# A two-layer decoder step on one core: page transfers moved to SyncE's queue, convolution rounds begun ahead of the first key step, the layer norm's root and reciprocal moved forward

## The edit

All page transfers of the attention but the first two pairs are issued by SyncE, in a new function, between the loads of the output weights. On TensorE, convolution rounds stand ahead of key steps, the prompt probabilities' turns come after the last scores, and the second sum of the layer norm before the token turns. ScalarE takes its root between the first and the second key-token copy, and VectorE its reciprocal and scaling ahead of the pool's output.

```diff
-MIX_ORDER = (... + ["att_s"] * 2 + ["att_k"] * 4 + ["att_pt"] * 2 + ["att_k"] * 2 + ["tok"] * 3 + ...)
+MIX_ORDER = (... + ["att_s"] * 2 + ["att_k"] * 6 + ["att_pt"] * 2 + ["tok"] * 3 + ...)
...
+            def cached_pages(L, first, end):
+                for n in range(first, end):
+                    numbers = page_numbers(sp, n)
+                    b = n - SAMPLES
+                    if b < 2:
+                        sp.wait_ge(acc_ready, passed(L, 0, TURNS["att_k"][n - 2]))
+                    elif b < 4:
+                        sp.wait_ge(score_done, L * (2 * SAMPLES) + SAMPLES)
+                    else:
+                        sp.wait_ge(v_used, L * (2 * SAMPLES) + b - 4 + 1)
+                    sp.sem_inc(sp_passed, 1)
+                    load_pages(sp, L, n, numbers)
...
-                square(L, "wout", a["w_out"], range(4))
+                for n in range(2):
+                    load(L, 0, UNITS["wout"] + n, by_cols[L, n])
...
+                cached_pages(L, 2, 3)
+                load(L, 0, UNITS["wout"] + 2, by_cols[L, 2])
+                cached_pages(L, 3, 2 * SAMPLES)
+                load(L, 0, UNITS["wout"] + 3, by_cols[L, 3])
...
-                for b in (2, 3, 6, 7):                       # GpSimd
-                    numbers = page_numbers(pool, b)
...
-                    load_pages(pool, L, SAMPLES + b, numbers)
...
                 def att_keys(b):                             # ScalarE
-                    act.wait_ge(pages_landed, 16)
-                    numbers = page_numbers(act, b + 2)
                     if b >= 2:
                         act.wait_ge(score_done, L * 16 + b - 1)
                     act.wait_ge(acc_ready, passed(L, 0, t))
                     copy(att_kt[...], G[...]).then_inc(kt_whole, 1)
-                    load_pages(act, L, b + 2, numbers)
                     act.drain()
                     act.wait_ge(acc_free, passed(L, 0, t - 1))
                     act.sem_inc(acc_free, 1)
...
-                for c in range(3):
+                key_tokens(0)
                 act.wait_ge(ln_var, L + 1)
                 act.activation(norm_r[:, :], M[:, STAT, 0:T], ACT.Sqrt, ...).then_inc(ln_root, 1)
+                key_tokens(1)
+                key_tokens(2)
...
-                for b in (4, 5):
-                    numbers = page_numbers(act, b)
...
-                    load_pages(act, L, SAMPLES + b, numbers)
...
                 tokens_free(2)                               # VectorE
+                dve.wait_ge(ln_root, L + 1)
+                dve.reciprocal(norm_r[:, :], norm_r[:, :])
+                for c in range(2):
+                    last = stt(conv_acc[:, c, :], conv_acc[:, c, :], par(L, "conv_ln_g", c), norm_r[:, :], ALU.mult, ALU.mult)
+                last.then_inc(ln_out, 1)
                 pair = acc(L, TURNS["pool"][0])
...
                 free(dve.tensor_copy(pstate[0:CBUF, 1, :], pair[0:CBUF, 1, 256:512]))
-                dve.wait_ge(ln_root, L + 1)
-                dve.reciprocal(norm_r[:, :], norm_r[:, :])
...
-                att_keys(0)                                  # TensorE
                 conv_taps(0, 0, 4)
+                att_keys(0)
+                conv_taps(0, 4, 8)
                 att_keys(1)
-                conv_taps(0, 4, 8)
+                conv_taps(1, 0, 4)
                 att_keys(2)
-                conv_taps(1, 0, 4)
+                conv_taps(1, 4, 8).then_inc(conv_summed, 1)
                 att_keys(3)
-                conv_taps(1, 4, 8).then_inc(conv_summed, 1)
+                att_keys(4)
+                <first sum of the layer norm>
+                att_keys(5)
+                att_scores(SAMPLES - 2)
+                <scores of the new tokens>
+                att_scores(SAMPLES - 1)
                 <turns of the prompt probabilities>
-                att_keys(4)
-                att_keys(5)
-                <first sum of the layer norm, scores of the new tokens, the last two att_scores>
+                <second sum of the layer norm>
                 tokens(0)
                 tokens(1)
-                <second sum of the layer norm>
```

More of the change, by code:

```diff
@@ L88 @@
 CX_ORDER += ["mkt", "mkt", "cx_s", "cx_s", "cx_pt", "cx_pt", "cx_o", "cx_o"]
-MIX_ORDER = (["state_in"] + ["win"] * 2 + ["q"] * 2 + ["win", "win", "att_k", "win", "att_k"] + ["att_s"] * 2 + ["att_k"] * 4
-             + ["att_pt"] * 2 + ["att_k"] * 2 + ["tok"] * 3 + ["pool", "state_out"] + ["att_o"] * 2 + ["pw"])
+MIX_ORDER = (["state_in"] + ["win"] * 2 + ["q"] * 2 + ["win", "win", "att_k", "win", "att_k"] + ["att_s"] * 2 + ["att_k"] * 6
+             + ["att_pt"] * 2 + ["tok"] * 3 + ["pool", "state_out"] + ["att_o"] * 2 + ["pw"])
 WIN_UNITS = (("cols", 1), ("cols", 2), ("q", 0), ("q", 1), ("k", 0), ("k", 1), ("cols", 0), ("cols", 7), ("cols", 8))
@@ L305, in trunk_kernel @@
         glu_done, shifted_landed, conv_summed = sem("glu_done"), sem("shifted_landed"), sem("conv_summed")
-        act_landed = [sem(f"act_landed{i}") for i in range(2)]
+        page_landed = [sem(f"page_landed{i}") for i in range(4)]
         s_rows_out = sem("s_rows_out")
-        kt_whole, act_passed, dve_passed = sem("kt_whole"), sem("act_passed"), sem("dve_passed")
+        kt_whole, dve_passed = sem("kt_whole"), sem("dve_passed")
         gate_in = sem("gate_in")
@@ L475, in kv_slot, with by_sp @@
             return n % 2 + (2 if n >= SAMPLES and n % 4 >= 2 else 0)
-        def by_act(mem, n):
-            return not mem and (2 <= n < SAMPLES + 2 or n in (SAMPLES + 4, SAMPLES + 5))
+        def by_sp(mem, n):
+            return not mem and n >= 2
         def kv_sem(mem, n):
-            return act_landed[n % 2] if by_act(mem, n) else kv_landed[kv_slot(n)]
+            return page_landed[kv_slot(n)] if by_sp(mem, n) else kv_landed[kv_slot(n)]
         def kv_value(L, mem, n):
@@ L607, in _ @@
                 win(L)
-                square(L, "wout", a["w_out"], range(4))
+                by_cols = a["w_out"].rearrange("l (k p) (m c) -> l m p k c", p=P, c=256)
+                for n in range(2):
+                    load(L, 0, UNITS["wout"] + n, by_cols[L, n])
+                if L == 0:
+                    sp.wait_ge(pages_landed, 16)
+                cached_pages(L, 2, 3)
+                load(L, 0, UNITS["wout"] + 2, by_cols[L, 2])
+                cached_pages(L, 3, 2 * SAMPLES)
+                load(L, 0, UNITS["wout"] + 3, by_cols[L, 3])
                 square(L, "cq", a["w_cq"], range(4))
@@ L723, in _ @@
                 pool.sem_inc(pooled, 1)
-                for b in (2, 3, 6, 7):
-                    numbers = page_numbers(pool, b)
[L726 to L730, removed]
-                    load_pages(pool, L, SAMPLES + b, numbers)
                 pool.wait_ge(acc_free, passed(L, 0, TURNS["state_out"][0]))
@@ L858, in att_keys @@
                     t = TURNS["att_k"][b]
-                    act.wait_ge(pages_landed, 16)
-                    numbers = page_numbers(act, b + 2)
                     if b >= 2:
                         act.wait_ge(score_done, L * 16 + b - 1)
-                        act.sem_inc(act_passed, 1)
                     act.wait_ge(acc_ready, passed(L, 0, t))
-                    act.sem_inc(act_passed, 1)
                     copy(att_kt[:, b % 2, :, :].rearrange("p h c -> p (h c)"), G[:, t % 2, :, :].rearrange("p e c -> p (e c)")).then_inc(kt_whole, 1)
-                    load_pages(act, L, b + 2, numbers)
                     act.drain()
@@ L901, in _, with key_tokens @@
                     if n == 8:
-                        for b in range(6):
+                        for b in range(SAMPLES):
                             att_keys(b)
[L904 to L916, removed]
+                            if b in (2, 4):
+                                prompt_exp(b - 2)
+                                prompt_exp(b - 1)
+                            if b == 4:
+                                act.wait_ge(conv_summed, L + 1)
+                                for c in range(2):
+                                    last = act.activation(conv_acc[:, c, 0:SEQ], M[:, CONV_SUMS[c], 0:SEQ], ACT.Identity, bias=par(L, "conv_dw_b", c))
+                                last.then_inc(conv_done, 1)
                 act.wait_ge(ln_centred, L + 1)
                 act.activation(conv_sq[:, :, :], conv_acc[:, :, :], ACT.Square).then_inc(ln_sq, 1)
+                for j in range(2):
+                    t = TURNS["att_pt"][j]
+                    act.wait_ge(acc_ready, passed(L, 0, t))
+                    copy(probs_t[:, 2 * j:2 * j + 2, :], G[:, t % 2, :, 0:384]).then_inc(acc_free, 1)
                 act.wait_ge(s_bias, L * 2 + 1)
                 act.activation(sprobs[:, :], sprobs[:, :], ACT.Exp, bias=sm(5), scale=DH ** -0.5, accum_out=sm(6)).then_inc(s_exp, 1)
-                for c in range(3):
+                def key_tokens(c):
                     n = P if c < 2 else TS
@@ L932, in _ @@
```

(37 more changed lines are left out.)

## The computation

```python
def mixer_groups(h, pos0, pool_buf, conv_buf, past_k, past_v, p):
    z = h @ p['w_in']
    y_pool, new_pool = pool_mix(z[..., :c1], pool_buf, pos0, p['pool_w'], p['pool_scale'])
    y_conv, new_conv = conv_mix(z[..., c1:c2], z[..., c2:c3], conv_buf, ...)
    q = partial_rope(rms_norm(...)); k = partial_rope(rms_norm(...)); v = ...
    k_all = jnp.concatenate([past_k, k], axis=1)     # samples: 256 cached keys each
    v_all = jnp.concatenate([past_v, v], axis=1)
    y_att = moba_attend(q, k_all, v_all, pos0)       # here: causal softmax attention
    y = jnp.concatenate([y_pool, y_conv, y_att], axis=-1) @ p['w_out']

def conv_mix(a, gate, buf, ...):
    h = a * jax.nn.sigmoid(gate)
    y = <depthwise convolution, 31 taps>(concatenate([buf, h])) + dw_b
    y = jax.nn.silu(layer_norm(y, ln_g, ln_b))
    return y @ pw_w + pw_b, ext[:, -CONV_BUF:]

past_k = cache_att_k[l][page_table]    # 2 pages of 128 tokens for each of 8 samples; 4 heads of 128
past_v = cache_att_v[l][page_table]
```

## Where the time went without the edit

| | before |
|---|---|
| median of 3 runs | 1470.45 us |
| the profiled execution's own time | 1470.24 us |
| its span in the profile | 1468.6 us |
| TensorE busy | 1422.3 us (97% of the span) |
| VectorE busy | 889.4 us (61%) |
| ScalarE busy | 601.9 us (41%) |
| GpSimd busy | 144.3 us (10%) |
| SyncE's queue: 204.46 MB | 46.4% of the 16 DMA engines' span |
| GpSimd's queue: 49.04 MB | 9.4% |
| ScalarE's queue: 11.71 MB | 2.6% |

### One profiled run, no edit

One profiled execution on the slowest core, in us unless ns is written; L12 is line 12 of the kernel. 1 busy time (PEld: TensorE's weight loads), 2 busy tenths in 40 slices (PEclk: granted clock), 3 DMA queues, 4 the chain that ended last, 5 costly groups with the idle time before them and its releaser, 6 DMA issues. The chain is left out here.

```text
span 1468.6 us, 28408 instructions
## 1 busy us (share of the span) xinstructions
PE 1422.3 (97%) x11160; PEld 1341.5 (91%) x11160; DVE 889.4 (61%) x1229; ACT 601.9 (41%) x858; POOL 144.3 (10%) x185
## 2 busy tenths in 40 slices
PE   5999999999999999999999999989999999999998
PEld 5999999968977799999999999989688779999998
DVE  5766657546756566665456664566466565766643
ACT  4333434444553343333343333343545433433332
POOL 4000001532010120000000000044110110000000
PEclk8999999999999999999999999999999999999999
DMA  9655544557467676664466555444575776555552
GB/s 263 174 163 159 171 158 151 176 166 244 161 233 267 231 195 172 171 171 158 136 166 171 167 161 173 158 147 158 176 248 172 269 255 203 161 159 159 161 178 92
DMA packets 301835, 266.40 MB, mean 181 GB/s; under 512 B 8126, under 2 KB 271860, under 8 KB 301718
## 3 DMA queue, kind: packets, MB, share of 16 engines
q1 hardware_dynamic: 280338, 204.46, 46.4%
q0 software_dynamic: 14160, 49.04, 9.4%
q10 hardware_dynamic: 7252, 11.71, 2.6%
HBM read 254.88 MB, written 8.56 MB: 179 GB/s over the span
## 5 line engine op out<-in xcount | busy, mean ns | idle before, releaser
L1034 DVE TENSOR_TENSOR w_lo<-raw_weights,w_hi 128x1024 fp32r<-128x1024 f32 (+2 forms) x404 | 464.0, 1191 | 152.3 <-ACT w_hi L770 151.3
L1510 PE MATMUL pairs<-h_hi,w_hi 128*128 128x288 f32 x1760 | 522.4, 297 | 14.5 <-DVE h_lo L1037 6.9
L1510 PE MATMUL pairs<-h_lo,w_hi 128*128 128x288 f32 x1760 | 522.5, 297 | 0.0
L1510 PE MATMUL pairs<-h_hi,w_lo 128*128 128x288 f32 x1760 | 520.1, 296 | 0.0
L770 ACT ACTIVATE w_hi<-raw_weights 128x1024 fp32r<-128x1024 f32 (+2 forms) x404 | 383.2, 998 | 281.0 <-PE pairs L1510 224.5
L1510 PEld LDWEIGHTS pairs<-h_hi,w_hi 128*128 128x128 f32 x1760 | 332.7, 189 | 18.2 <-issue 10.7
L1510 PEld LDWEIGHTS pairs<-h_lo,w_hi 128*128 128x128 f32 x1760 | 332.5, 189 | 0.5
L1510 PEld LDWEIGHTS pairs<-h_hi,w_lo 128*128 128x128 f32 x1760 | 332.4, 189 | 0.0
L1510 PE MATMUL pairs<-g_lo,w_hi 128*128 128x288 f32 x704 | 208.3, 296 | 0.0
L1510 PE MATMUL pairs<-g_hi,w_lo 128*128 128x288 f32 x704 | 207.4, 295 | 0.0
L1510 PE MATMUL pairs<-g_hi,w_hi 128*128 128x288 f32 x704 | 207.2, 294 | 0.0
(11 more groups left out here) (286 smaller groups left out, 1519.0 us busy)
## 6 DMA issues: line engine op xcount, KB each, us to landing
raw_weights<-in_w_ffn_in SPq DMA_DIRECT2D x176, 512.0 KB
raw_weights<-in_w_ffn_out SPq DMA_DIRECT2D x32, 1024.0 KB
raw_weights<-in_w_in SPq DMA_DIRECT2D x18, 1024.0 KB
mem_kv<-in_cache_mem_k POOLq DMA_DIRECT2D x16, 1024.0 KB, 5.4
raw_weights<-in_w_ckv SPq DMA_DIRECT2D x16, 1024.0 KB
raw_weights<-in_w_ffn_out SPq DMA_DIRECT2D x16, 768.0 KB
raw_weights<-in_w_out SPq DMA_DIRECT2D x8, 1024.0 KB
raw_weights<-in_w_cq SPq DMA_DIRECT2D x8, 1024.0 KB
```

The costliest lines, as they stand in the source:

```text
L1034: return dve.tensor_tensor(out, in0, in1, op)
L1510: return pe.matmul(out, lhsT, rhs, start=start, stop=stop, **kw)
```

## Forecast, written ahead of the run

TensorE, busy for 1422.3 of 1468.6 us, was taken as the bound. Waits were to give 2 us a layer, 4 us in all, and the clock 1 us; the forecast was 1465.5 us, within 1460 to 1471.

## On the chip

The kernel now needs 0.68% more time.

| | before | after |
|---|---|---|
| median (range, runs) | 1469.43 us (1465.98 to 1471.72, 5) | 1478.51 us (1478.32 to 1479.84, 5) |
| ratio after to before | | 1.0068 (95% interval 1.0056 to 1.0080) |
| profiled execution, its span | 1470.24 us, 1468.6 us | 1479.71 us, 1477.8 us |
| SyncE's queue | 204.46 MB, 46.4% | 219.14 MB, 49.3% |
| ScalarE's queue | 11.71 MB, 2.6% | 1.22 MB, 0.3% |

A forecast was written before the change was run, and what follows sets the result against it.

The forecast's parts named there:

- the sum: Both mixers: 2 us a layer from four waits, 4 us in all, and 1 us for layer 0's low clock.
- the strongest way to a slower end: Pages share SyncE's queue, last issued serially: 4 us wait a layer, low clock in both, near 1477 us; slower by over 0.5%: 0.07.
- four waits: TensorE's waits in layer 0's touched part, 1.15, 0.60, 0.55 and 2.65 us; 2 us a layer counted as won.
- The wait before the prompt scores: 1.15 us, ended by ScalarE handing on the buffer after a copy and two page issues; without issues about 0.4 us go.
- The 0.60 us before the key turns: TensorE's wait in layer 0, claimed to be filled by the convolution round, which now stands ahead.
- The 0.55 us before the last scores: TensorE's wait for ScalarE's copy, claimed to go because the copy no longer queues behind issues and number loads.
- The 2.65 us before the pointwise product: Wait for VectorE's first attention output pair, behind reciprocal and scaling; claimed mostly split over earlier turns, 0.5 us counted.
- a third of a chance of winning the 3 us of layer 0 back: Low clock after the pointwise wait cost layer 0 about 3 us; it may not return, a third counted, 1 us.

The follow-up runs named there:

- the kernel with pages in time: The changed kernel with page numbers of the last four value pairs read ahead and GpSimd's output writes held until the last value page is used: 1465.79 us, ratio 0.9965.

## Afterwards

### Why the prediction was wrong

**The main cause.** The kernel is 9 us slower (1478.51 against 1469.43 us) because the last two pairs of value pages come late: in the profile TensorE waits 4.45 us for them in layer 0 and 5.10 us in layer 1, and in both layers a stretch at the low clock follows. With only these two pairs put back on GpSimd the kernel took 1467.26 us. They are late for two reasons. SyncE handles the last four pairs one after the other, and reads two page numbers, waits and issues two transfers for each, where ScalarE and GpSimd had worked side by side; and GpSimd, freed of the pages, sends its output writes ahead of these two pairs or beside them, where it used to issue both pairs before the writes. In layer 0 the first of the two pairs went out among the writes, from 343.2 us, and its pages took 5.4 and 6.3 us to land; the second went out only from 347.1 us and took 3.3 and 3.6 us. Mending one reason leaves the other: reading the page numbers ahead alone left 1475.45 us, holding the writes until the pages were used alone 1472.07 us, both together 1465.79 us, where the kernel before took 1470.66 us beside the first two and 1470.80 us beside the last.

**The step that failed** is that the sum had no term for the arrival of the value pages. The prediction moved TensorE's end forward and took the transfers to be in time; pages on one shared queue, issued one after the other, with 4 us of waiting a layer and a low clock in both layers, stood there only as the strongest way to a slower end, at about 1477 us, with a chance of 0.07 for slower by over half a per cent. That is what happened, to within 2 us. The profile before held the warning: ScalarE took 3.6 us to issue two pairs beside GpSimd, so four pairs in one row take about twice that, from the first release at about 337 us to 344 or later, and a page landed in 3.5 us (median of this tile before). That makes about 348 us, while the sum itself moved TensorE's start on the last two pairs from 349.96 us to between 345 and 348, depending on the clock. Of the two dangers it named, the queue shared with the weights and the issue one after the other, the first did not show: with the other twelve pairs left on SyncE's queue the kernel took 1467.26 us. The writes set free it did not name.

**Freed work collides.** The prediction did not ask what GpSimd would do without its pages. Its writes now start at 341.3 us, when two pairs are still to be issued. Before they started at 342.2 us; with the new order and all pages put back on ScalarE and GpSimd, at 344.4 us. In the two microseconds from 344 the DMA engines are full (share 1.05, 409 GB/s), and a read of one page number, 0.27 us in the median, took 1.54 us. With the numbers read ahead a page needed up to 7.4 us from issue to landing while the writes ran, and 5.4 us at most with the writes held; with the writes held and the numbers not read ahead, 3.7 us at most. So the writes lengthened the landing, and so did sending the pages close together. The Trainium skill, "DMA: Bandwidth & Descriptors", section "Queues, rings and completion order", says that each DMA engine alternates between the queues that have work for it, packet by packet. The slower landing beside another queue's writes (7.4 against 5.4 us) agrees.

**The terms of the order.** The prediction counted a gain of 2 us a layer from four waits. The wait before the prompt scores went from 1.15 to 0.61 us, a gain of 0.54 us where 0.4 was counted. The 0.60 us before the key turns was filled, but a wait of 0.56 us in layer 0 and 1.3 us in layer 1 for a key page came later, of the same size or more. The 0.55 us before the last scores did not go. Before, issues did hold back ScalarE's copy there; now nothing does, but the layer norm's first sum, which TensorE used to work on meanwhile, stands elsewhere, and it waits for the copy's own 1.02 us. With the new order and the issues still on ScalarE this wait was 1.4 and 1.0 us. The 2.65 us before the pointwise product became 0.43, 0.32 and 0.70 us at earlier turns, 1.2 us less in all (0.5 counted). Yet 2 us a layer were too many: with the pages in time and the clock full in both profiles, layer 1 takes 75.69 instead of 75.99 us, a gain of 0.3 us. The new order without the moved pages took 1469.15 us beside 1470.66 us, no change clear of the noise.

**The clock.** The mixers' busy time in the changed kernel, against the one with pages in time, is 74.6 against 71.6 us in layer 0 and 73.9 against 71.8 us in layer 1, with the same matmuls: of the difference between these two, 3.0 and 2.1 us are the low clock, 3.8 and 5.2 us are idle time. After the page waits of layer 0 the granted clock was 0.50 from 352 to 357 us, the lower of the two levels, 1.2 GHz, and one product with the output weights took 0.44 us there and 0.29 us behind it. The Trainium skill, "TensorE: Matmul & The Clock Gate", section "Part 1: The HAM clock gate", also gives half or full rate as the two states of the gate, and the stretch at 0.50 agrees. The prediction counted a third of a chance of winning the 3 us of layer 0 back. In the profile of the kernel with pages in time the fall is gone and layer 0 takes 75.62 instead of 79.16 us. It is gone too, in one profiled execution, with the new order and the pages put back (granted clock 1.00, 78.17 us).

**The forecast's number.** 1465.5 us is near what the kernel takes once the pages come in time (1465.79 us), but not by the terms of the sum: of the 3.8 us that the two mixers of that profile save, 3.5 us are in layer 0, where the low clock didn't come, and 0.3 us in layer 1; its span is 5.6 us shorter, so 1.8 us lie outside the mixers, where nothing was changed. That the forecast is so near this other kernel's time is luck.

### What to carry to other kernels

When work moves off a queue, ask two things: how long the new issuer needs for the whole row in turn (number reads, waits, issues), against the moment the reader comes to the last piece; and what the old issuer will send now that nothing stands before it. Here an earlier reader and a later transfer cost more together than the sum of both, so price the two parts of a change together. And here a wait that a reordering removed came back in part as smaller ones at earlier turns: follow the buffers before counting it as won.

### What the runs showed of the hardware that was not expected

Reading a page number into a register on SyncE took 0.27 us (median of 56). One read in each layer took far longer, 1.54 and 1.43 us, both while GpSimd's writes ran and the DMA engines were full or nearly so (busy share 0.92 to 1.05 in the stretches of 2 us around). With only the pages moved and the old order, one in each layer took 1.16 and 1.89 us. With GpSimd's writes held the longest of 56 took 0.58 us, and with the last numbers read before the writes began also 0.58 us. So the writes slowed not only the pages' transfers, but also the program that issues them; whether the full DMA engines do it, or something else that goes with the writes, is not shown. Beside GpSimd's writes in layer 0:

```profile
L494 SPq TENSOR_LOAD <-pages x1: 1537/1537/1537, 345.0 to 345.0; - x1
```

A wait of 2.65 us was followed by the low clock in layer 0 of the kernel before (granted clock 0.56 over the next 7 us) and by the full clock in layer 1 (1.00 over the next 4 us), after the same wait. With only the pages moved, the same products behind the same wait took 3.25 and 3.62 us, against 2.21 us at the full clock. Why the same wait ends so differently is open.
